# Halo rows of a two-layer encoder kernel as packed stationary operands, with pair bias taken from the heads' buffers

## What was changed

The stationary operand of a halo group has 128 columns. Before, hi and lo of a row tile of 128 (or, for O, the 64 halo rows beside 64 columns of something else) took them in separate matmuls. Now the 64 halo rows' hi and lo parts stand side by side in one stationary operand, and two products (by the weights' hi, by their lo) stand in for three. The bank's first 64 rows then hold what came of hi, the last 64 what came of lo, and VectorE adds the two: by a copy and an add for G and KV, by a second add into X1 for O. The fourth product, lo by lo, is now in the sum too. GpSimd packs the halo columns of layer 0's input once. In the B windows a pair's bias is no longer loaded to a buffer of its own, but read from the two heads' own buffers, in two passes of 64 rows; these buffers are loaded again once the pair's step has read them. The products of Q and K groups with the roots are separate words ("prepare") in VectorE's list. All order lists are drawn up anew; the diff shows them by one line.

```diff
--- before.py
+++ after.py
+def packed(gr):
+    return gr.what in ("O", "KV", "G") and gr.i == 0
+
+
...
+zeros lo.1.0 lo.1.1 lo.2.0 fold lo.2.1 ones lo.3.0 pack lo.3.1 lo.4.0 lo.4.1 lo.5.0 lo.5.1 lo.6.0 lo.6.1 lo.7.0 lo.7.1
...
-        yTP = at("yTP", [P, 2, NK + 1, HD], F32R, r_ht + 8192)
+
+        yTP = at("yTP", [P, NK, 2, HD], F32R, r_ht + 8192)
         yTF = at("yTF", [P, 2, NK, P], F32R, r_ht + 16384)
-        hT1 = at("hT1", [P, OWN, 2, NK, P], F32R, r_ht + 8192)
+        hT1P = at("hT1P", [P, NK, 2, HD], F32R, r_ht + 8192)
+        hT1 = at("hT1", [P, 2, NK, P], F32R, r_ht + 16384)
         r_l1 = r_ht + 40960
...
-        BIAS_P = at("BIAS_P", [P, 7 * P], F32, r_b + 6144)
+        hT0P = at("hT0P", [P, NK, 2, HD], F32R, r_b + 6144)
...
 
-        def halo_place(k):
-
-            return 1 + (EARLY_K["O"] + LATE_K["O"]).index(k)
+        def halo_columns(gr, k):
+            tile = {"O": yTP, "KV": hT1P, "G": hT0P}[gr.what]
+            return tile[:, k, :, :].rearrange("p a t -> p (a t)")
 
         def operands(gr, a, b, k):
             block, half = half_of(gr, k)
             w = W[slot_of(block)]
             if gr.what in EARLY_K:
                 w = WR[slot_of(block)][:, :, half, HALF * gr.n:HALF * gr.n + HALF]
-                if gr.what == "O" and gr.i == 0:
-
-
-                    place = halo_place(k)
-                    return yTP[:, a, place - 1:place + 1, :].rearrange("p c t -> p (c t)"), w[:, b, :]
+                if packed(gr):
+                    return halo_columns(gr, k), w[:, b, :]
                 return (yTF if gr.what == "O" else yT1)[:, a, k, :], w[:, b, :]
             if gr.what in ("K", "Q"):
                 pair = gr.i // 2 if gr.what == "K" else gr.i
                 return w[:, a, k, P * pair:P * pair + P], hT0[:, b, k, token_range(gr)]
             if gr.what == "V" and gr.n == 0:
                 return hT0[:, a, k, P * gr.i:P * gr.i + P], WVF[:, b, k, :]
+            if packed(gr):
+                return halo_columns(gr, k), w[:, b, k, :]
             if gr.what in ("V", "G"):
                 t = gr.i + (T0 if gr.what == "G" else 0)
                 return hT0[:, a, k, P * t:P * t + P], w[:, b, k, :]
-            return hT1[:, gr.i, a, k, :], w[:, b, k, :]
+            return hT1[:, a, k, :], w[:, b, k, :]
...
         def pe_group(gr, part):
-            per = len(gr.ks) * len(TERMS)
+            terms = ((HI, HI), (HI, LO)) if packed(gr) else TERMS
+            per = len(gr.ks) * len(terms)
             before = None
             for m in range(per // 2 * part, per // 2 * (part + 1)):
-                k, (a, b) = gr.ks[m // len(TERMS)], TERMS[m % len(TERMS)]
-                if m == 0 or k == 4 and m % len(TERMS) == 0:
+                k, (a, b) = gr.ks[m // len(terms)], terms[m % len(terms)]
+                if m == 0 or k == 4 and m % len(terms) == 0:
                     group_sources(gr, 0 if m == 0 else k)
                 if m == 0:
                     wait(pe, s_j, gr.g - NT + 1 if gr.g < NT + 3 else gr.g - 2)
                     if gr.g == NT + 2:
                         pe.wait_ge(s_rr, 1)
+                    if gr.what == "G" and packed(gr) and gr.n == 0:
+                        pe.wait_ge(s_pack, 1)
                 block, half = half_of(gr, k)
                 if gr.first and block == 0:
-                    if m % (2 * len(TERMS)) == 0:
+                    if m % (2 * len(terms)) == 0:
                         pe.wait_ge(s_first_lo, k // 2 + 1)
-                elif gr.first and m % len(TERMS) == 0 and (block, half) != before:
+                elif gr.first and m % len(terms) == 0 and (block, half) != before:
                     pe.wait_ge(s_w[splits_lo(block, half)], split_number(block, half))
                     before = block, half
                 lhsT, rhs = operands(gr, a, b, k)
...
+        def sums_before(gr):
+            return sum(packed(g) and g.what in ("G", "KV") for g in GROUPS[:gr.g])
+
+        def dve_prepare(gr):
+            j = bank_of(gr)
+            dve.wait_ge(s_proj, gr.g + 1)
+            if gr.what == "K":
+                if gr.n == 0 and gr.i < 2:
+                    dve.wait_ge(s_rr, gr.i + 2)
+                nc.vector.tensor_tensor(j[:, 0:width(gr)], j[:, 0:width(gr)], R[:, token_range(gr)], ALU.mult)\
+                    .then_inc(s_kq, 1)
+            elif gr.what == "Q":
+                if gr.n == 0 and gr.i == 0:
+                    dve.wait_ge(s_rr, 1)
+                tokens = j[:, 0:QR_TOKENS]
+                nc.vector.scalar_tensor_tensor(tokens, tokens, -0.125, R[:, token_range(gr)],
+                                               ALU.mult, ALU.mult).then_inc(s_kq, 1)
+            else:
+
+                if gr.what == "G":
+                    wait(dve, s_sg, 32 * gr.n)
+                    by_hi = SG0[HD:P, :]
+                else:
+                    unit = UNITS.index(gr)
+                    if unit >= 2:
+                        dve.wait_ge(s_tr, TUSE["rot", unit - 2] + 1)
+                    by_hi = QR[unit % 2][HD:P, :]
+                nc.vector.tensor_copy(by_hi, j[0:HD, 0:CB]).then_inc(s_byhi, 1)
+                dve.wait_ge(s_byhi, sums_before(gr) + 1)
+                nc.vector.tensor_tensor(j[HD:P, 0:CB], j[HD:P, 0:CB], by_hi, ALU.add).then_inc(s_sum, 1)
+
...
             if gr.what in "KQ":
                 act.wait_ge(s_kq, rooted(gr) + 1)
+            elif packed(gr):
+                act.wait_ge(s_sum, sums_before(gr) + 1)
             else:
                 act.wait_ge(s_proj, gr.g + 1)
...
         def dve_group(gr):
             j = bank_of(gr)
-            if gr.what in ("O", "O1", "Q1", "K", "Q"):
+            if gr.what in ("O", "O1", "Q1"):
                 dve.wait_ge(s_proj, gr.g + 1)
             else:
                 dve.wait_ge(s_jhi, gr.e + 1)
...
                                                      V[kind][:, t, :, HI, :].bitcast(F32), ALU.mult, ALU.subtract)
             elif gr.what == "K":
                 tok = token_range(gr)
-                if gr.n == 0 and gr.i < 2:
-                    dve.wait_ge(s_rr, gr.i + 2)
-                nc.vector.tensor_tensor(j[:, 0:width(gr)], j[:, 0:width(gr)], R[:, tok], ALU.mult).then_inc(s_kq, 1)
-                dve.wait_ge(s_jhi, gr.e + 1)
                 for h in range(2):
                     head = gr.i // 2 * 2 + h
                     ins = nc.vector.tensor_tensor(KX[other(h), head, tok], j[own(h), 0:width(gr)],
                                                   KX[own(h), head, tok].bitcast(F32), ALU.subtract)
             elif gr.what == "Q":
-                if gr.n == 0 and gr.i == 0:
-                    dve.wait_ge(s_rr, 1)
-                tokens = j[:, 0:QR_TOKENS]
-                nc.vector.scalar_tensor_tensor(tokens, tokens, -0.125, R[:, token_range(gr)],
-                                               ALU.mult, ALU.mult).then_inc(s_kq, 1)
-                dve.wait_ge(s_jhi, gr.e + 1)
                 for h in range(2):
                     head = 2 * gr.i + h
                     for (tokens, lo), (_, hi) in zip(query_places(LO, head), query_places(HI, head)):
...
                 cols = slice(HALF * gr.n, HALF * gr.n + HALF)
                 if gr.ks == EARLY_K["O"]:
                     dve.wait_ge(s_xr[gr.i], 16)
-                    ins = nc.vector.tensor_tensor(X1[:, gr.i, cols], j[:], X1[:, gr.i, cols], ALU.add)
                 else:
                     dve.wait_ge(s_j, part_before(gr) + 1)
+                if packed(gr):
+                    nc.vector.tensor_tensor(X1[HD:P, 0, cols], j[0:HD, :], X1[HD:P, 0, cols], ALU.add)\
+                        .then_inc(s_part0, 1)
+                    dve.wait_ge(s_part0, sum(packed(g) and g.what == "O" for g in GROUPS[:gr.g]) + 1)
+                    ins = nc.vector.tensor_tensor(X1[HD:P, 0, cols], j[HD:P, :], X1[HD:P, 0, cols], ALU.add)
+                else:
                     ins = nc.vector.tensor_tensor(X1[:, gr.i, cols], j[:], X1[:, gr.i, cols], ALU.add)
...
             ks = slice(4 * c, 4 * c + 4)
-            return use, sources, [hT1[:, t, hl, ks, :] for hl in range(2)]
+            if t == 0:
+                return use, sources, [hT1P[:, ks, hl, :] for hl in range(2)], four(use)[:, :, HD:P]
+            return use, sources, [hT1[:, hl, ks, :] for hl in range(2)], four(use)
 
...
-                places = slice(halo_place(ks[0]), halo_place(ks[-1]) + 1)
-                return use, sources, [yTP[:, hl, places, :] for hl in range(2)], \
+                return use, sources, [yTP[:, chunks, hl, :] for hl in range(2)], \
                     bank_columns[:, 0:HD * len(ks)].rearrange("p (k t) -> p k t", k=len(ks))
...
                 step_a = w // 2 * STEPS + s
-                bias = BIAS_A[step_a % 3]
+                biases = [(slice(0, P), BIAS_A[step_a % 3])]
                 dve.wait_ge(s_bias, step_a + 1)
             elif i == 0:
-                bias = BIAS_P
-                dve.wait_ge(s_ckp, 32 * (w // 2 * (HB // 2) + h // 2 + 1))
```

(105 more changed lines are left out.)

80 lines of the change are left out of this document (37 added, 43 removed).

## The program it belongs to

```python
def layer_ab(x, norm_g, w_in, rel_bias, f_bias, w_out):
    h = rms_norm(x, norm_g)
    proj = h @ w_in
    qa, ka, va, qb, kb, vb, f_logit, gate = split_cols(
        proj, [W_A, W_A, W_A, W_B, W_B, W_B, N_HEADS_B, W_A + W_B])
    log_f = jax.nn.log_sigmoid((f_logit + f_bias).astype(jnp.float32))
    ya = chunked_relbias_attention(heads(qa, 8), heads(ka, 8), heads(va, 8), rel_bias)
    yb = forgetting_attention(heads(qb, 8), heads(kb, 8), heads(vb, 8), log_f)
    # forgetting attention: scores + cumsum(log f)[t] - cumsum(log f)[s] for s <= t
    y = jnp.concatenate([ya, yb], axis=-1) * jax.nn.silu(gate)
    return x + y @ w_out

def layer_c(x, norm_g, w_in, sinks, w_out):
    h = rms_norm(x, norm_g)
    q, k, v, gate = split_cols(h @ w_in, [1024, 128, 128, 1024])
    q, k = rope(q, pos), rope(k, pos)
    # window: own chunk of 64 rows and the one before it, 16 query heads, 2 key heads, sinks
    y = sliding_window_sink_gqa(q, k, v, sinks) * jax.nn.silu(gate)
    return x + y @ w_out

# x is (1, 1024, 1024) float32; layer_ab, then layer_c, then a last rms_norm
```

## Where the time went without the edit

| | |
|---|---|
| time, median of 3 | 395.46 us (378.49 to 395.77) |
| profiled execution, its own time | 378.4 us |
| profiled execution, span of the slowest core | 376.6 us |
| spans of the 8 cores | 374.8 to 376.6 us |
| mean granted TensorE clock of the cores | 0.985 to 0.996 |
| TensorE busy (matmul) | 358.8 us, 95% |
| VectorE busy | 226.0 us, 60% |
| ScalarE busy | 220.8 us, 59% |
| GpSimd busy | 157.8 us, 42% |
| moved by DMA | 55.26 MB, mean 147 GB/s |

### Profiler output for the unedited kernel

One profiled execution on the slowest core, in us unless ns is written; L12 is line 12 of the kernel. 1 busy time (PEld: TensorE's weight loads), 2 busy tenths in 40 slices (PEclk: granted clock), 3 DMA queues, 4 the chain that ended last, 5 costly groups with the idle time before them and its releaser, 6 DMA issues.

```text
span 376.6 us, 6879 instructions; the slowest of 8 cores (374.8 to 376.6 us)
## 1 busy us (share of the span) xinstructions
PE 358.8 (95%) x2534; PEld 337.7 (90%) x2534; DVE 226.0 (60%) x615; ACT 220.8 (59%) x438; POOL 157.8 (42%) x126
## 2 busy tenths in 40 slices
PE   7699999999999999999999999999989999979992
PEld 5599988999999999999888999999978889969881
DVE  2998458654645654143655562645696668569865
ACT  3578983646645445345433660653678487898952
POOL 0002752500735932260440002466424359878980
PEclk9899999999999999999999999999999999999998
DMA  7999830788046154006803507146667628998501
GB/s 203 319 316 289 263 92 3 160 194 218 3 118 149 23 147 126 3 3 173 210 2 101 124 7 183 21 128 150 212 167 240 180 67 269 265 310 231 140 5 56
DMA packets 20625, 55.26 MB, mean 147 GB/s; under 512 B 5600, under 2 KB 7648, under 8 KB 20592
## 3 DMA queue, kind: packets, MB, share of 16 engines
q1 hardware_dynamic: 20448, 54.80, 52.5%
q10 hardware_dynamic: 144, 0.03, 0.0%
HBM read 53.47 MB, written 0.56 MB: 143 GB/s over the span
## 4 chain that ended last, share of the span: by engine, by line
PE 77%; DVE 7%; DMA 6%; ACT 5%; issue 3%; SPq 1%; DVEq 0%; ACTq 0%
PE J L706 55%; PE PV L1064 5%; PE T L972 5%; DMA WRAW<-in_w_in 5%; PE S L1040 4%; DMA xt<-in_xt 2%; PE S L706 2%; PE T L706 2%; PE PV L1341 1%; PE PV L1078 1%; DVE PT L981 1%; DVE L L1116 1%; PE PV L706 1%; PE S L1326 1%; ACT PT L977 1%
## 5 line engine op out<-in xcount | busy, mean ns | idle before, releaser
L617 POOL TENSOR_TENSOR W<-WRAW,W 128x1024 fp32r<-128x1024 f32 x45 | 109.5, 2450 | 158.1 <-ACT W L612 157.7
L706 PE MATMUL J<-W,hT 128*128 128x256 f32 x912 | 118.0, 285 | 0.0
L706 PEld LDWEIGHTS J<-W,hT 128*128 128x128 f32 x912 | 112.2, 191 | 0.5 <-DVE hT L1584 0.2
L706 PE MATMUL J<-hT,W 128*128 128x512 f32 (+2 forms) x576 | 100.1, 330 | 0.0
L706 PEld LDWEIGHTS J<-hT,W 128*128 128x128 f32 x576 | 88.5, 189 | 7.7 <-POOL W L617 0.3
L612 ACT ACTIVATE W<-WRAW 128x1024 fp32r<-128x1024 f32 x48 | 49.9, 1057 | 17.7 <-DMA WRAW<-in_w_in 17.5
L977 ACT ACTIVATE PT<-T 128x512 fp32r<-128x512 f32 (+2 forms) x56 | 24.7, 485 | 35.7 <-PE T L972 20.3
L981 DVE TENSOR_TENSOR PT<-T,PT 128x512 fp32r<-128x512 f32 (+2 forms) x56 | 28.7, 548 | 15.5 <-ACT PT L977 15.5
L1084 ACT ACTIVATE L<-L,negm 128x640 f32<-128x640 f32 (+2 forms) x24 | 23.3, 972 | 24.7 <-DVE negm L1116 24.7
L814 DVE TENSOR_TENSOR KX<-J,KX 64x512 fp32r<-64x512 f32 (+1 forms) x32 | 19.4, 606 | 21.2 <-ACT KX L760 21.0
L617 POOL TENSOR_TENSOR WR<-WRRAW,WR 128x1024 fp32r<-128x1024 f32 x11 | 26.4, 2419 | 12.7 <-ACT WR L612 12.7
(11 more groups left out here) (183 smaller groups left out, 504.4 us busy)
## 6 DMA issues: line engine op xcount, KB each, us to landing
WRAW<-in_w_in SPq DMA_DIRECT2D x48, 512.0 KB, 7.1
WRRAW<-in_w_out SPq DMA_DIRECT2D x16, 512.0 KB, 6.9
xt<-in_xt SPq DMA_DIRECT2D x8, 512.0 KB, 11.4
XN<-in_x_rows SPq DMA_DIRECT2D x8, 512.0 KB, 10.2
BIAS_B<-cum_forget SPq DMA_DIRECT2D x8, 512.0 KB, 7.9
BIAS_P<-cum_forget SPq DMA_DIRECT2D x8, 224.0 KB, 8.5
HK<-in_ext_bias SPq DMA_DIRECT2D x8, 192.0 KB, 5.4
WVFRAW<-in_w_first SPq DMA_DIRECT2D x4, 264.0 KB, 6.1
```

Of the source, the lines that this page charges most:

```text
L617: eng.tensor_tensor(parts[LO], raw, parts[HI].bitcast(F32), ALU.subtract)\
L706: mm = nc.tensor.matmul(bank_of(gr)[:, 0:width(gr)], lhsT, rhs, start=(m == 0), stop=(m == per - 1))
```

## Expected

TensorE was taken to bound the kernel: 378.4 us before, less 9.3 us of matmuls, plus 1.5 us of new waits, gave 370.6 us, range 366.5 to 376.5 us.

## On the chip

New time over old: 0.9965, so close to no change.

The changed kernel took 377.79 us (median of 20 runs) beside 379.25 us for the kernel before (20 runs); the ratio is 0.9965, with a 95% interval of 0.9951 to 0.998. So it is faster, but by a third of a per cent, where 2% was forecast. The profiled execution has a span of 377.4 us on its slowest core. It is one of the longer ones: its own time is 379.1 us, and its eight cores average 374.2 us, where 372.3 us is the average of 156 core spans of the 20 runs.

What follows compares the result with a forecast made beforehand.

Steps and rivals of the forecast that it cites:

- What bounds the kernel: Whole kernel: TensorE, busy for 358.8 of 376.6 us, sets the span, so work leaving its instruction stream shortens it.
- The term for the matmuls: Halo groups on TensorE: 40 matmuls of 256 columns (5.2 us) and 16 of 512 (4.1 us) leave, saving 9.3 us.
- The one term for new waits: Output stage and layer 1's keys: TensorE waits for banks that are freed later, costing about 1.5 us.
- The way to the other side: B windows: bias loads queued behind weight loads stall TensorE about 5 us in each of two windows; about 380 us.
- The price of the bias in two passes: VectorE, pair bias: eight more passes of 0.62 to 0.68 us, 5.2 us in all, with most of VectorE's added work hidden.
- The root products as words of their own: VectorE's list: splitting these products off as separate items can only shorten VectorE's waits for ScalarE; no size given.

## Review

### Why the prediction was wrong

The main cause. The packing itself paid: with three products put back in the packed groups the cores took 6.9 us more (376.6 against 369.7 us, averages of cores at full clock, a mean granted clock above 0.96). What took it back is a wait that the newly drawn lists bring into layer 1. ScalarE's new list has the split of an output weight block ahead of the first exponentials of layer 1, so it stands still until that block has landed. TensorE, waiting for the exponentials, sat idle for 1.0 to 5.0 us by core in the profiled execution (3.1 us on average) and then, where it was idle longest, worked at a granted clock of about 0.54 for 6.5 us. With that one word (an item of the list) moved back, the cores at full clock took 369.7 us on average instead of 371.4 us on the same chip, and the slowest 371.9 instead of 375.7 us. With the load itself made earlier instead (a row of the last norm fetched behind it) they took 369.5 us. The kernel before has 375.3 us.

The sum, as an estimate from these runs: the matmuls give 6.9 us; the new lists and VectorE's added work cost 1.3 us (376.6 us with three products and the split moved back, against 375.3 us before); the wait costs 3.8 us on the slowest core. That leaves a gain of 1.8 us, beside the 1.3 to 1.5 us measured. The 3.8 us is the least firm of the three, as it compares the longest of 22 spans with the longest of 14.

**What bounds the kernel: right.** It was said that TensorE bounds the kernel. The 6.9 us show it: the matmuls are not hidden behind anything.

**The term for the matmuls: too large.** 40 matmuls of 256 columns and 16 of 512 were priced at 9.3 us. The halo gates were worth 3.4 us and the halo outputs 3.7 us, near their prices of 4.1 and 4.1 us. The eight matmuls of layer 1's keys, priced at 1.0 us, were worth nothing that can be seen: 36.4 us in that stretch with two products, 36.4 and 36.5 us with three, on cores whose clock held and with the split moved back in both. Behind them TensorE waits for VectorE's split of a weight block, 0.8 us with two products and 0.2 us with three.

**The one term for new waits, 1.5 us for banks freed later: the step that failed.** It put the new waits at the output stage and layer 1's keys, where VectorE has more to do. There the loss was about that size: 1.4 us in the output stretch (41.1 us with three products and the new lists, against 39.7 us before), which two adds of 0.69 us per group, one behind the other, may explain, and the lists too; no run parts the two. The new lists gave back as much in the long stretch ahead (246.1 us with three products against 247.3). But the large wait is on neither the packing nor its VectorE work. The prediction gave the redrawn lists no term of their own and didn't read, for each word that waits for a load, what stands behind it on its engine. What it left out cost 1.7 us on the average core and 3.8 us on the slowest. The wait does not need a TensorE that is ahead: with three products and the new lists TensorE enters layer 1 when it did before the change (319.4 against 319.1 us), and still waited 0 to 2.8 us for the exponentials; moving the split back was worth 1.4 us there. The lead of about 7 us adds to it: the wait was 1.3 us on average there and 3.1 us in the changed kernel's profiled execution.

**The loss to the clock: not in the sum.** After 5.0 us of idle time on the slowest core, 24 matmuls took 5.12 us where 24 took 2.95 us on core 4 of the same execution. The first are 0.213 us per matmul of 256 columns, which is the lower of the clock's two levels, 1.2 GHz. The Trainium skill, "TensorE: Matmul & The Clock Gate", section "What's actually happening", says that the clock gate that watches TensorE's activity has two states, half and full rate. The trace agrees for these two stretches.

With the wait away, the clock still fell on some cores and not on others of the same execution. In each kernel the two kinds can be compared by their layer 1 stretch, which took 35.6 to 37.1 us before the change, without any fall:

| kernel | clock fell | clock held |
|---|---|---|
| the split moved back | 37.5, 37.5 us | 36.4 us; 37.3 us with a wait of 1.0 us for VectorE |
| the norm's row fetched later | 37.5 to 37.6 us, four cores | 35.9, 35.9 us |
| the split moved back, three products | 37.5, 37.6 us | 36.4, 36.5 us |
| the split moved back, layer 1's scores spread out on TensorE | 38.5, 38.5, 38.6 us | 37.6 us |

So a fall goes with 0.9 to 1.7 us, and where the clock held and no other wait came in, layer 1 took 35.9 to 36.5 us, about what it took before (36.0 us on average). By this, the falls make about half of the 1.2 us that layer 1 still costs more with the split moved back (37.2 us on average), and all of the 1.0 us that it costs more with the row fetched later (37.0 us). It is a comparison of cores, as no run took the falls away. Spreading the four runs of scores, as the list before had them, didn't: TensorE then stood 2.1 us at GpSimd's split of a weight block, and the cores took 371.1 us instead of 369.7.

**The time is that of the slowest core.** The sum was made as if all cores did alike, as before (374.8 to 376.6 us). The new wait depends on when a load lands, and so differs by core: 370.6 to 377.4 us in one execution. On the average of the cores the change gained about 3 us (372.3 against 375.3 us); the time gained only 1.3 to 1.5 us. With the split moved back the cores still lie apart (366.8 to 371.3 us in one execution), by the clock in layer 1 and by the start of the kernel: TensorE's first stretch, with its waits for the first weights, took 30.1 to 33.6 us by core.

**The way to the other side: the right kind, the wrong load.** It was feared that the bias rows, loaded later into the heads' own buffers, would stall TensorE for 5 us in each of two windows. VectorE waited for such a load once, for 1.6 to 2.2 us on six of the eight cores, and TensorE for none. The stall came by another load, an output weight block behind others in the queue, and on ScalarE. The 5 us feared for one such stall lie near the 3.8 us that it cost the slowest core; the two stalls feared would have cost more.

**The price of the bias in two passes: right.** Eight more passes at 0.61 to 0.69 us, on an engine with room; nothing on TensorE's waits shows them.

**The root products as words of their own: right, and worth nothing that shows.** It was said that this can only shorten VectorE's waits for ScalarE. Ahead of the subtractions for the keys these waits fell from 21.0 to 2.3 us on the slowest core, on an engine that does not bound the kernel; no run tried it alone.

### What to carry to other kernels

When order lists are redrawn, and when the bounding engine gets faster, ask for each in-order engine that feeds it which word in its list waits for a load that isn't needed yet, and what urgent word stands behind it. Here one such word cost the slowest core 3.8 of the 6.9 us gained. Price the lists as a change of their own: put the saved work back with the new lists kept, and see what they cost alone (1.3 us here, and 1.4 us more for the one word). Look at all cores: a wait on a load's landing differs by core, and the slowest one is the time.

### What was not expected of the hardware

- The same six loads of output weights, 512 KB each, landed after medians of 8.7 to 12.4 us by core in one execution of the changed kernel, and of 7.2 to 8.3 us where one fetch of 0.5 MB was issued behind them instead of ahead.
- TensorE's granted clock fell to 0.61 behind 3.1 us in which it was busy for 2.27 us and its longest wait was 0.5 us, and to 0.54 after 5.0 us of idle time. Before the change it stayed at 1.00 through 4 us in which TensorE was busy for 1.76 us (core 7, from 334 us). With one and the same list it fell on some cores and held on others.
- On VectorE a copy or an add over 64 partitions and 256 columns took 0.42 and 0.44 us, and a bias pass over 64 partitions as long as one over 128 (0.69 us), so that a pass split by partitions cost double.
